# Output projection and first embedding projection on raw fp32 weights, with a reordered weight stream

### Which function is being tuned?

```python
def retention_mixer(x, w_in, gn_g, w_out):
    ...
    y = jax.nn.silu(g) * head_layer_norm(o, gn_g)
    return y.astype(x.dtype) @ w_out          # (S, 2048) @ (2048, 1024)

def reference(x, p, ...):
    alpha = (2.0 * DEPTH) ** 0.25
    for i in range(DEPTH):
        ...
        x = layer_norm(alpha * x + h, ln_mix_g[i], ln_mix_b[i])
        x = layer_norm(alpha * x + sq_relu_mlp(x, mlp_w1[i], mlp_w2[i]), ln_ffn_g[i], ln_ffn_b[i])
        gate = jax.nn.sigmoid(x @ ple_w_gate[i])
        x = x + gate * (p[i] @ ple_w_proj[i])
```

### Which lines change?

The output projection and the first embedding projection no longer split their weights or their right-hand operand: `d_form` issues one fp32 matmul of 192 columns per k-step straight from the raw buffer, and `y` is a plain fp32 tensor. A raw buffer of such a chunk comes free when TensorE has used it (`direct_used`), no longer when VectorE has split it. Three more raw buffers (`raw_out`) serve the output weights. Four tiles instead of six are opened first, and the last head's mean comes after 8 k-steps instead of 24. Six chunks of the up projection are placed between the output chunks in the stream and are split between the residuals. The residual of the first norm needs one addition, not two.

```diff
@@ -69,7 +70,9 @@
-FIRST_O, OPEN_O, FIRST = 6, 3, 4
+FIRST_O, OPEN_O, FIRST = 4, 3, 4
+DIRECT = ("w_o", "ple_w0")
+RAW_OUT = 3
...
@@ -90,10 +93,15 @@
-    plan += [("w_o", 2 * m + c) for c in range(2) for m in range(FIRST_O)]
-    plan += [("w_o", c) for c in range(2 * FIRST_O, 2 * KT)]
+    outs = [("w_o", 2 * m + c) for c in range(2) for m in range(FIRST_O)] + [("w_o", c) for c in range(2 * FIRST_O, 2 * KT)]
+    early = W_SLOTS + 3
+    for i, chunk in enumerate(outs):
+        plan.append(chunk)
+        n = i - (2 * KT - 1 - 2 * (early - 1))
+        if n >= 0 and n % 2 == 0:
+            plan.append(("up0", n // 2))
     plan += [("ple_w0", c) for c in range(2)]
-    plan += [("up0", m) for m in range(FF_T)]
+    plan += [("up0", m) for m in range(early, FF_T)]
...
@@ -240,21 +249,26 @@
-V_FIRST, O_FIRST = NTH["w_v", 0], NTH["w_o", 0]
+V_FIRST, V_LAST, UP_FIRST = NTH["w_v", 0], NTH["w_v", RET_HEADS * DV_T - 1], NTH["up0", 0]
 W_SINCE = {n: slot for slot, n in enumerate(
-    [V_FIRST - KT + 2, V_FIRST - KT + 3, V_FIRST + 2, O_FIRST + FIRST_O, NTH["ple_w0", 0], NTH["ple_w0", 1]], W_SLOTS)}
+    [V_FIRST - KT + 2, V_FIRST - KT + 3, V_FIRST + 2] + [UP_FIRST + W_SLOTS + i for i in range(3)], W_SLOTS)}
 assert len(W_SINCE) == W_MORE
 W_SPIN, W_TURNS, W_MASKS = list(W_SINCE)[3:]
 W_GATES = [V_FIRST - KT - 1, V_FIRST - KT - 1, V_FIRST - 1, None, None, None]
-W_BORROWED, O_LAST = range(W_SLOTS, W_SLOTS + 3), NTH["w_o", 2 * KT - 1]
+W_BORROWED = range(W_SLOTS, W_SLOTS + 3)
+W_PLACE = slot_plan(len(WEIGHTS), W_SLOTS, dict.fromkeys(W_SINCE, 1), dict.fromkeys(W_BORROWED, V_LAST - W_SLOTS - 2),
+                    dict(zip(W_SINCE, W_GATES)))
+assert max(n for n, (s, _) in enumerate(W_PLACE) if s in W_BORROWED) <= V_LAST
+OUT_SINCE = CHUNKS.index(("w_o", 0))
 RAW_SINCE = IN_STREAM[NTH["swa_q", 6]]
-W_PLACE = slot_plan(len(WEIGHTS), W_SLOTS, dict.fromkeys(W_SINCE, 1), W_BORROWED, O_LAST - W_SLOTS - 3, dict(zip(W_SINCE, W_GATES)))
-assert max(n for n, (s, _) in enumerate(W_PLACE) if s in W_BORROWED) <= O_LAST
 PARTS_SINCE, PARTS_UNTIL = IN_STREAM[NTH["gate0", 6]], IN_STREAM[NTH["up1", 4]]
-PARTS_SLOTS = range(RAW_SLOTS, RAW_SLOTS + len(RAW_PARTS))
-RAW_PLACE = slot_plan(len(CHUNKS), RAW_SLOTS, {PARTS_SINCE: len(RAW_PARTS), RAW_SINCE: RAW_MORE}, PARTS_SLOTS, PARTS_UNTIL)
+OUT_SLOTS = range(RAW_SLOTS, RAW_SLOTS + RAW_OUT)
+PARTS_SLOTS = range(OUT_SLOTS.stop, OUT_SLOTS.stop + len(RAW_PARTS))
+RAW_PLACE = slot_plan(len(CHUNKS), RAW_SLOTS, {OUT_SINCE: RAW_OUT, PARTS_SINCE: len(RAW_PARTS), RAW_SINCE: RAW_MORE},
+                      dict.fromkeys(OUT_SLOTS, CHUNKS.index(("w_o", 2 * KT - 1)) - RAW_SLOTS - RAW_OUT + 1)
+                      | dict.fromkeys(PARTS_SLOTS, PARTS_UNTIL))
...
@@ -367,7 +380,7 @@
-        y = far("y", 0, [P, RET_HEADS * DV_T, 2, WIN], F32R)
+        y = far("y", 0, [P, RET_HEADS * DV_T, WIN])
...
@@ -380,6 +393,7 @@
+        raw += [wide(f"raw_out{i}", i * CHW, [P, CHW]) for i in range(RAW_OUT)]
...
@@ -440,6 +453,13 @@
+        def released(engine, n):
+
+            if CHUNKS[n][0] in DIRECT:
+                engine.wait_ge(direct_used, DIRECT_UPTO[n])
+            else:
+                engine.wait_ge(raw_lo, SPLITS_UPTO[n])
+
...
@@ -473,7 +493,10 @@
-                    sp.wait_ge(raw_lo, before + 1)
+                    released(sp, before)
+                elif n == OUT_SINCE:
+
+                    sp.wait_ge(w_used, NTH["w_v", 2 * DV_T] + 1)
...
@@ -602,8 +625,47 @@
-                    pe.wait_ge(raw_lo, IN_STREAM[n] + 1)
+                    pe.wait_ge(raw_lo, SPLITS_UPTO[IN_STREAM[n]])
                 return W_PLACE[n][0]
+
+            taken, owed = [0], [0]
+
+            def direct_chunk():
+
+                n = DIRECT_STREAM[taken[0]]
+                taken[0] += 1
+                slot = RAW_PLACE[n][0]
+                pe.wait_ge(raw_in[slot], 16 * (RAW_NTH[n] + 1))
+                return raw[slot]
+
+            def release(mm):
+
+                if owed[0]:
+                    mm.then_inc(direct_used, owed[0])
+                    owed[0] = 0
+
+            def d_form(jobs, chunks, right, ready=None, order=None, between=None):
+
+                banks, slots = [bank(job) for job in jobs], {}
+                order = order or [(j, k) for k in range(chunks * KT) for j in range(len(jobs))]
+                nth = [k // KT * len(jobs) + j for j, k in order]
+                last = {n: i for i, n in enumerate(nth)}
+                asked = -1
+                for i, (j, k) in enumerate(order):
+                    if between is not None and i == between[0]:
+                        between[1]()
+                    if nth[i] not in slots:
+                        slots[nth[i]] = direct_chunk()
+                    if ready is not None and k > asked:
+                        ready(k)
+                        asked = k
+                    b, w, end = banks[j], slots[nth[i]], k == chunks * KT - 1
+                    mm = pe.matmul(ps[:, b, 0:WIN], w[:, k % KT * P:(k % KT + 1) * P], right(k), start=k == 0, stop=end)
+                    if end:
+                        mm.then_inc(bank_full[b], 1)
+                    else:
+                        release(mm)
+                    owed[0] += last[nth[i]] == i
...
@@ -630,6 +692,8 @@
+                    if i == 0:
+                        release(mm)
...
@@ -800,28 +864,26 @@
-            t_form([("o", m) for m in range(FIRST_O)], 2, lambda k: y[:, k, :, :], ready=y_ready, order=o_order,
-                   between=(3 * KT, lambda: head_mean(RET_HEADS - 1)))
+            d_form([("o", m) for m in range(FIRST_O)], 2, lambda k: y[:, k, :], ready=y_ready, order=o_order,
+                   between=(KT, lambda: head_mean(RET_HEADS - 1)))
             for m in range(FIRST_O, KT):
-                t_form([("o", m)], 2, lambda k: y[:, k, :, :])
-
-            part_slot = [None]
+                d_form([("o", m)], 2, lambda k: y[:, k, :])
+
+            part = [None]
             def ple0(c, b):
                 if c % 2 == 0:
-                    part_slot[0] = chunk()
-                s = part_slot[0]
+                    part[0] = direct_chunk()
                 for m in (2 * c, 2 * c + 1):
                     to = ps[:, b, m % 2 * WIN:(m % 2 + 1) * WIN]
                     for k in range(PLE_T):
                         w = slice((m % 4 * PLE_T + k) * P, (m % 4 * PLE_T + k + 1) * P)
-                        first = pe.matmul(to, wh[s][:, w], pw0[:, k, 0, :], start=k == 0, stop=False)
-                        if m % 4 == k == 0:
-                            first.then_inc(w_used, 1)
-                        pe.matmul(to, wh[s][:, w], pw0[:, k, 1, :], start=False, stop=False)
-                        mm = pe.matmul(to, wl[s][:, w], pw0[:, k, 0, :], start=False, stop=k == PLE_T - 1)
+                        mm = pe.matmul(to, part[0][:, w], p_raw0[:, k, :], start=k == 0, stop=k == PLE_T - 1)
+                        if k == 0:
+                            release(mm)
                 mm.then_inc(bank_full[b], 1)
+                owed[0] += c % 2
...
@@ -1046,6 +1108,9 @@
+                    if CHUNKS[n][0] in DIRECT:
+                        done[0] += 1
+                        continue
...
@@ -1060,10 +1125,10 @@
-                            act.wait_ge(y_raw_last, DV_T)
+                            act.wait_ge(y_done_last, 1)
                         elif w == W_MASKS:
-                            act.wait_ge(y_done, RET_HEADS - 1)
+                            act.wait_ge(y_done_last, 1)
...
@@ -1131,7 +1195,7 @@
-            def head_moments_of(h, meanwhile=lambda: None):
+            def head_moments_of(h):
...
@@ -1141,13 +1205,8 @@
-                meanwhile()
                 act.wait_ge(head_var, h + 1)
                 act.activation(spread[:, 1, :], spread[:, 0, :], ACT.Sqrt, bias=eps[:, 0:1]).then_inc(head_sd, 1)
-
-            def head_hi(h):
-                act.wait_ge(y_raw, h + 1)
-                act.activation(y[:, h * DV_T:(h + 1) * DV_T, 0, :], zbuf[:], ACT.Copy).then_inc(y_hi, 1)
...
@@ -1178,22 +1237,12 @@
-                if t == 2:
-                    head_hi(0)
-                if t == 5:
-                    head_hi(1)
             for h in range(2, 4):
                 for m in range(DV_T):
                     value(h, m)
                     if (h, m) == (3, 1):
-                        head_moments_of(2, lambda: split(O_FIRST + 2))
-
-            split(O_FIRST + 3)
-            head_moments_of(3, lambda: head_hi(2))
-            for m in range(DV_T):
-                split(O_FIRST + 4 + min(m, 2))
-                act.wait_ge(y_raw_last, m + 1)
-                act.activation(y[:, (RET_HEADS - 1) * DV_T + m, 0, :], zlast[:, m, :], ACT.Copy).then_inc(y_hi, 1)
+                        head_moments_of(2)
+            head_moments_of(3)
...
@@ -1223,11 +1272,9 @@
-            for m in range(KT):
-                split(AHEAD[last_chunk(("o", m))] if m < KT - 1 else NTH["up0", 2])
-                if m > 0:
```

(86 more changed lines are left out.)

### Where does the old version spend its time?

One profiled execution on the slowest core, in us unless ns is written; L12 is line 12 of the kernel. 1 busy time (PEld: TensorE's weight loads), 2 busy tenths in 40 slices (PEclk: granted clock), 3 DMA queues, 4 the chain that ended last, 5 costly groups with the idle time before them and its releaser, 6 DMA issues.

```text
span 702.9 us, 10435 instructions; the slowest of 8 cores (693.7 to 702.9 us)
## 1 busy us (share of the span) xinstructions
PE 658.6 (94%) x3890; PEld 605.1 (86%) x3890; DVE 510.8 (73%) x742; ACT 375.8 (53%) x578; POOL 68.0 (10%) x84
## 2 busy tenths in 40 slices
PE   4999999999999999889599999999997888999987
PEld 3888888989999899889599999999996666888866
DVE  4565343887537986777768997666777888989887
ACT  4422221377425645445367665454496667777773
POOL 0066461500010000000200000000020000000000
PEclk9999999999999999989599999999999999999997
DMA  7944435487625645248758787777766976899980
GB/s 218 311 140 129 117 97 96 107 236 227 210 65 169 212 152 180 91 144 260 190 189 261 240 266 216 241 240 228 242 189 216 328 233 177 228 314 343 321 295 32
DMA packets 40499, 143.22 MB, mean 204 GB/s; under 512 B 4800, under 2 KB 5616, under 8 KB 40448
## 3 DMA queue, kind: packets, MB, share of 16 engines
q1 hardware_dynamic: 38160, 135.55, 62.5%
q0 software_dynamic: 2288, 7.00, 4.3%
HBM read 141.22 MB, written 1.31 MB: 203 GB/s over the span
## 4 chain that ended last, share of the span: by engine, by line
PE 51%; issue 28%; DVE 10%; DMA 6%; ACT 3%; POOL 2%; DVEq 0%; SPq 0%; ACTq 0%; POOLq 0%
PE ps L628 8%; PE ps L643 5%; PE ps L646 4%; PE ps L647 4%; PE ps L706 4%; PE ps L711 4%; PE ps L710 4%; PE ps L632 3%; PE ps L749 3%; PE ps L753 3%; PE ps L752 3%; DVE wl L1428 2%; DMA raw<-in_gate 2%; DMA masks<-in_decay 1%; DMA raw<-in_x_feat 1%
## 5 line engine op out<-in xcount | busy, mean ns | idle before, releaser
L1428 DVE TENSOR_TENSOR wl<-raw,wh 128x1024 fp32r<-128x1024 f32 x143 | 175.8, 1243 | 44.6 <-ACT wh L1067 43.6
L1067 ACT ACTIVATE wh<-raw 128x1024 fp32r<-128x1024 f32 x143 | 149.3, 1055 | 107.5 <-PE ps L628 73.3
L628 PE MATMUL ps<-xw,wh 128*128 128x384 f32 x472 | 139.1, 364 | 1.9 <-DVE wl L1428 1.7
L632 PE MATMUL ps<-xw,wl 128*128 128x192 f32 x472 | 119.0, 252 | 0.0
L628 PEld LDWEIGHTS ps<-xw,wh 128*128 128x128 f32 x472 | 89.6, 190 | 2.7 <-issue 2.5
L632 PEld LDWEIGHTS ps<-xw,wl 128*128 128x128 f32 x472 | 91.1, 193 | 0.2
L706 PE MATMUL ps<-xs,wh 128*128 128x512 f32 x128 | 52.0, 407 | 10.4 <-DVE xs L1449 10.4
L628 PE MATMUL ps<-h,wh 128*128 128x384 f32 x208 | 60.0, 359 | 0.0
L632 PE MATMUL ps<-h,wl 128*128 128x192 f32 x208 | 52.4, 252 | 0.0
L711 PE MATMUL ps<-xs,wl 128*128 128x512 f32 x128 | 51.5, 402 | 0.0
L710 PE MATMUL ps<-xs,wh 128*128 128x512 f32 x128 | 51.5, 402 | 0.0
(11 more groups left out here) (335 smaller groups left out, 1575.6 us busy)
## 6 DMA issues: line engine op xcount, KB each, us to landing
raw<-in_up SPq DMA_DIRECT2D x45, 512.0 KB, 5.2
raw<-in_down SPq DMA_DIRECT2D x43, 512.0 KB, 4.7
raw<-in_w_g SPq DMA_DIRECT2D x16, 512.0 KB, 4.8
raw<-in_x_tok SPq DMA_DIRECT2D x16, 512.0 KB, 5.0
raw<-in_w_v SPq DMA_DIRECT2D x16, 512.0 KB, 4.7
raw<-in_w_o SPq DMA_DIRECT2D x16, 512.0 KB, 4.1
raw<-in_gate SPq DMA_DIRECT2D x10, 512.0 KB, 5.3
raw_window<-in_up SPq DMA_DIRECT2D x9, 512.0 KB, 7.9
```

Of the source, the lines that this page charges most:

```text
L628: first = pe.matmul(ps[:, b, 0:2 * WIN], wh[s][:, w], x, start=k == 0, stop=False)
L632: mm = pe.matmul(ps[:, b, WIN:2 * WIN], wl[s][:, w], x[:, 0], start=False, stop=k == chunks * KT - 1)
L1067: act.activation(wh[slot][:], raw[r][:], ACT.Copy).then_inc(raw_hi, 1)
L1428: dv.tensor_tensor(lo, src, hi.bitcast(F32), ALU.subtract).then_inc(raw_lo, 1)
```

### How fast was the old version?

| | before |
|---|---|
| time, median of 3 | 703.97 us (702.87 to 713.79) |
| profiled execution | 704.73 us, span 702.9 us on the slowest core |
| TensorE matmul busy | 658.6 us (94%) |
| VectorE busy | 510.8 us (73%) |
| ScalarE busy | 375.8 us (53%) |
| DMA | 143.22 MB, mean 204 GB/s |
| splits on VectorE into `wl` (143 of them) | 175.8 us, 1243 ns each |
| the same splits on ScalarE into `wh` | 149.3 us, 1055 ns each |

### What was predicted before the run?

TensorE was taken to bound the stretch from output projection through first norm to first up matmul. Up starting 15.4 us earlier, less 1 us for late transfers, gave 704.0 - 14.4 = 689.6 us, range 685 to 697.

### Did it help?

Change in run time: -1.4%.

The changed kernel takes 694.8 to 698.2 us (seven executions, median 695.5), against 702.9 to 704.8 us before (five, median 703.9): 8.4 us less. The ratio on record, which rests on more executions, is 0.9857 with a 95% interval of 0.9811 to 0.9904, that is 6.8 to 13.3 us less, with the 8.4 us inside it. In more than half of the 20 executions of either kernel some cores ran at a lower clock and the time was longer; with these in, the medians are 712.64 us after and 712.42 us before, and they say nothing on the change. The forecast was 689.6 us, 14.4 us less, with a range of 685 to 697.

What follows compares the result with a forecast made beforehand.

Steps and rivals of the forecast that it cites:

- the sum: Output projection through first norm: up starts at about 338 us instead of 353.4, 15.4 us earlier; less 1 us, 689.6 us.
- The price of a raw product: Output projection: a raw fp32 matmul costs about 0.325 us against 0.286 for a pair; 128 steps lose TensorE 5.0 us.
- The length of the projection: Output projection: 41.6 + 0.3 + 1.5, about 43.5 us instead of 46.0, its only wait being for the last head's mean.
- VectorE no longer behind: First norm: with splits gone, VectorE's last addition comes within 1 us of the last projection matmul, at 330.8 us.
- The reason for the lag before: End of the old projection: VectorE was 9 us behind, its last addition at 341.44 us; splits gone, it should keep up.
- From the last addition to up: First norm: 7 us, from the second norm's 5.7 us at full clock, with twelve raw embedding matmuls (3.9 us) between.
- Late transfers behind it: Up projection: its chunks are already split, so the earlier start should hold; 1 us subtracted for late transfers.
- The way feared for a slower end: Raw buffers come free late: nine output chunks each waited for by 3.6 us, 32 us lost, end near 722; slower: 0.02.

### Why was the prediction right in its direction and wrong in size?

The main cause of the gain: six up chunks now arrive and are split while TensorE still multiplies output weights, so that the residual additions and the norm, which come behind such splits in the order of VectorE and ScalarE, are done earlier. From the first projection matmul to the first up matmul the mean of the eight cores went from 65.5 to 58.2 us. With the six up chunks put back behind the output chunks in the stream, and no other edit, this stretch took 68.4 us and the kernel 704.07 us, the time of before. The placement also needs room on VectorE, which the raw products give, as their chunks need no split: with 16 empty VectorE operations of a split's size put in, the stretch took 65.7 us. Relief of VectorE brings only part of the gain alone: in the kernel before, with VectorE's splits of 15 output chunks narrowed to an eighth of their columns, the stretch took 62.8 us. The early stream with split output weights, without raw products, was not run.

The forecast gain was 14.4 us; the medians of 703.9 us before and 695.5 us after give 8.4 us. The forecast was made for the slowest core, whose stretch was to shrink by 15.4 us; it went from 67.3 to 61.4 us there, and by 7.3 us on the mean of the eight cores. That six of seven times lie under 697 us, the end of the range, is owed to the width of the range and not to the sum. Two steps failed: that TensorE would have one short wait and a full clock in the projection, and that VectorE would be within 1 us of it at the end.

Point by point:

- *The price of a raw product: right.* It was put at 0.325 us against 0.286 us for a pair of fp32r matmuls, 5.0 us more over 128 steps. Sixteen raw matmuls take 5.20 us in the trace after, 0.325 us each. The working was loose: it read the price from eleven records in 1.95 us, two records to a matmul, and plain division of that gives 0.355 us. The 0.325 us come out when the last record's own 0.33 us are taken off and the rest is divided by ten. The 24 pairs, from 286.4 to 293.21 us, are 0.284 us each.
- *The length of the projection: wrong.* It was put at 43.5 us, 2.5 us less than before on the slowest core. On the mean of eight cores it took 47.7 us, against 47.3 before, and 48.6 on the slowest. The waits for splits went, 5.5 to 6.4 us on each core, but the raw products took 5.0 us and the sum had other terms too small or not at all. The wait ahead of the last head's mean was 2.4 us, not 1.5, and the mean itself took 0.7 us at full clock, not 0.3. The clock fell behind that wait on seven of eight cores: on core 0 the granted clock was 0.66 from 287.8 to 292.8 us, a mean of the levels of 1.2 and 2.4 GHz, while core 5 kept 1.00 through the same wait and was done in 45.1 us. And on five cores TensorE waited 0.8 to 1.9 us for output chunks. These waits come with the up chunks placed among them: with the up chunks behind the output chunks no core waited for one. With the mean issued after 24 k-steps again, as before, the projection took 44.2 us: this one step is 3.5 us.
- *VectorE no longer behind: half right.* The last addition was to begin within 1 us of the last matmul. On the mean it began 3.1 us behind it, instead of 6.5 before. The sum counted what VectorE has to do, not what it stands behind: the split of the sixth up chunk waits for its transfer, ahead of the residuals of the last two tiles. With that split moved behind the last residual, the addition began within 0.1 us.
- *The reason for the lag before: half right.* VectorE was put 9 us behind, read at the second addition on the slowest core, and with the splits of output weights gone it was to keep up. VectorE was indeed at work: on that core it was busy for 20.17 of the 22.90 us up to the last addition, with nine splits, but only four of these were of output chunks. With VectorE's splits of 15 output chunks narrowed to an eighth, the projection ended 3.7 us earlier and the last addition 3.1 us earlier, so that the lag was 7.1 us. What remained ahead of the residuals were splits of embedding and up chunks. With those moved behind the residuals, and nothing else changed, the lag was 2.4 us, but the fourth up chunk then kept the norm waiting for its transfer by about 10 us, and the stretch took 69.1 us. So neither the order on VectorE nor its load alone brought the gain; the early place in the stream, with room to split, did.
- *From the last addition to up: right on most cores.* It was put at 7 us; it was 6.4 us on five cores whose clock stayed at 1.00, and 8.0 to 9.7 us on the three whose clock there was 0.79 to 0.65. The Trainium skill, "TensorE: Matmul & The Clock Gate", section "What's actually happening", states the two levels of 1.2 and 2.4 GHz, and that activity decides between them. The cores agree in that the clock falls after waits, and they show that the same wait does not bring it down on each core.
- *Late transfers behind it: right or better.* 1 us was subtracted; from the first up matmul to the first gate matmul 0.3 us were lost.

The sum: this stretch was to take 51.6 us (286.4 to 338), and took 58.2. With the mean back at 24 steps and the last up split behind the residuals, it took 52.0 us. So these two steps are what the forecast left out of the stretch. That they also bring the time to 689.6 us is not shown: the kernel with both took 697.2 to 700.0 us, the one with only the mean moved 690.9 to 694.7 us, and the ratio of the one with both to before was 0.983, with an interval of 0.974 to 0.992. The way feared for a slower end, nine output chunks waited for by 3.6 us each, did not come: one to three were waited for, by 0.8 to 1.9 us in all on the cores that waited.

### What carries over to other kernels?

Where engines take work in order, ask of each operation on the path what stands ahead of it and what that waits for; an engine's busy time alone does not tell. With the six up chunks later in the stream VectorE was busy for less of the projection (16.1 us against 21.0), and the lag was longer (12.2 us against 3.1). Work that is done ahead, such as splitting the next stage's weights, should be placed so that its data has landed. Moving it behind the operations that someone waits for helps only where it is not needed soon after: for one split that gave 3.1 us of which 0.9 went again, for five in the kernel before it gave nothing. An experiment that gives a load back shows that there is no room for it, not that it was the cause; the one that takes it away from the kernel before is needed too.

### What did the runs show of the hardware?

A wait of 2.4 us ahead of one small matmul cost 1.7 us more through the clock: for the mean and the 16 raw products behind it, core 5 at clock 1.00 took 5.9 us (289.91 to 295.83 us), core 2 took 7.6 us (290.87 to 298.48 us) at a mean clock of 0.78, and the other six took 7.6 us as well. The same execution had cores of both kinds. In the norm, from the last residual addition to the first up matmul, the three cores with a clock of 0.65 to 0.79 took 1.7 to 3.3 us longer than the five at 1.00.

A true fp32 matmul of 128 x 128 weights and 192 columns costs 0.325 us and stands in the trace as two records, 0.163 us apart; the pair of fp32r matmuls of 384 and 192 columns that it replaces costs 0.286 us.
